# First products and attention of a Strassen-style fp32 trunk: the third weight pair is prepared by GpSimd, its loads are queued last, and several waits move

### What is the reference?

```python
h = rms_norm(x, pre_norm[0])                      # x: (1, 4096, 1024) f32
proj = h @ w_in_a[0]                              # 1024 -> 3*1024 + 1536 + 512
b_gate, c_gate, u = split(proj[..., :3072], 3)
z = c_gate * u
mix = b_gate * (conv_w[0]*z[t-2] + conv_w[1]*z[t-1] + conv_w[2]*z[t])
gate, q = proj[..., 3072:4608], proj[..., 4608:]
kv = rms_norm(mem, mem_g) @ w_mem_kv[0]           # mem: (1, 256, 1024)
k, v = split(kv, 2)                               # 4 heads of 128
mem_o = softmax(q @ k.T * 128**-0.5) @ v
y = (concat([mix, mem_o]) * silu(gate)) @ w_out[0]
out = x + rms_norm(y, post_norm[0])
```

### What does the change do?

The weights of the third pair are loaded behind all token loads. Its sums (R5, R6, R3, R7) and the low halves of R1, R5, R6 and R3 are made by GpSimd (`first_sum`, `first_split`), no longer by VectorE; ScalarE makes its high halves later. The load of the gains moves from ScalarE's queue to the head of SyncE's, that of X11 of the second pair behind the first four token pieces. The first four groups of `multiply_first` start on the high halves alone and wait for the low halves afterwards. The second `spread` comes two matmul groups later and writes another bank. In the last round the transposition waits for each quarter of the probabilities, the gating of the attention output (`gate`) moves to the end of an earlier step, and one evacuation of ScalarE moves behind the attention's copies. Left out of the diff here: one offset rounded up to 64 bytes, later steps for some loads and stores of memory weights and queries, and the splits of the first two key/value blocks placed after the previous block's evacuation.

```diff
...
@@ -313,7 +314,7 @@
         bank_x = psum[:, 2, :]
         bank_b = psum[:, 3, :]
         rs_kept = nc.dram_tensor("rs_kept", [NT + 1, T], f32, kind="Internal").ap()
-        spread_rs = [psum[:, 4, :], psum[:, 5, :]]
+        spread_rs = [psum[:, 1, :], psum[:, 5, :]]
         kv_out = psum[:, 5, 0:NM]
         v_out = psum[:, 6:8, :]
         scores = psum[:, 4:6, :].rearrange("p a (b m) -> p (a b) m", b=2)
@@ -661,27 +662,28 @@
             def load_first_row(tile, c):
                 sp.dma_start(first_row(tile, c), rows_of(tile, c)).then_inc(first_row_dma[tile][c], 16)
 
+            sp.dma_start(gains[:], in_gains).then_inc(gains_dma, 16)
             for n in range(HK):
                 load_first_x(0, n)
+            load_raw(1, X11)
             for p in range(DIRECT):
                 load_raw(p, X21)
             load_first_x(0, 4)
             load_raw(0, X12)
-            for x in (X21, X22, X11):
-                load_raw(DIRECT, x)
             load_first_x(0, 5)
             load_raw(1, X12)
             for c in range(SUB):
                 load_first_row(1, c)
             load_raw(0, X22)
             load_first_x(1, 0)
+            load_raw(1, X22)
             load_first_x(1, 1)
-            load_raw(1, X22)
-            load_raw(DIRECT, X12)
             for c in range(SUB):
                 load_first_row(0, c)
             load_first_x(1, 2)
             load_first_x(1, 3)
+            for x in (X11, X21, X22, X12):
+                load_raw(DIRECT, x)
             for p, r in ORDER[:UNITS0]:
                 keep_unit(p, r)
                 if r == R1 and p < PAIRS - 1:
...
@@ -811,6 +813,42 @@
                                pattern=[[-1, P]], channel_multiplier=1).then_inc(consts_set, 1)
             pool.dma_start(conv_w[:], conv).then_inc(taps_dma, 16)
 
+            def first_sum(r):
+                x11, x21, x22, x12 = [raw(DIRECT, x) for x in (X11, X21, X22, X12)]
+                if r == R5:
+                    raw_landed(pool, DIRECT, X21)
+                    raw_landed(pool, DIRECT, X22)
+                    args = st_w[:, 0, :], x21, x22, ALU.add
+                elif r == R6:
+                    raw_landed(pool, DIRECT, X11)
+                    pool.wait_ge(w_sum, 1)
+                    args = st_w[:, 1, :], st_w[:, 0, :], x11, ALU.subtract
+                elif r == R3:
+                    raw_landed(pool, DIRECT, X12)
+                    pool.wait_ge(w_lo, 2)
+                    pool.wait_ge(w_sum, 2)
+                    args = st_w[:, 0, :], x12, st_w[:, 1, :], ALU.subtract
+                else:
+                    pool.wait_ge(w_lo, 3)
+                    pool.wait_ge(w_sum, 3)
+                    args = st_w[:, 1, :], x11, x21, ALU.subtract
+                pool.tensor_tensor(*args).then_inc(w_sum, 1)
+
+            def first_split(r):
+                u = UNIT_OF[DIRECT, r]
+                pool.wait_ge(w_hi, BUILT[u] + 1)
+                pool.tensor_tensor(slots[:, u % SLOTS, 1, :], unit_source(DIRECT, r), slots[:, u % SLOTS, 0, :].bitcast(f32),
+                                   ALU.subtract).then_inc(w_lo, 1)
+
+            first_sum(R5)
+            first_split(R1)
+            first_sum(R6)
+            first_split(R5)
+            first_split(R6)
+            first_sum(R3)
+            first_split(R3)
+            first_sum(R7)
+
             def load_row(tile, c):
 
                 if tile == 2 and c == 0:
...
@@ -1106,6 +1144,10 @@
                         dst = src if kind == "g" else mix[:, OF[r], :]
                     nc.scalar.activation(dst, src, ACT.Silu).then_inc(silu_done, 1)
 
+            def silu_later(p, r):
+
+                return kind_of(p) == "g" and r == R3
+
             def keys_values(b):
 
                 act.wait_ge(unit_done, KV_UNIT[b, 1] + 1)
...
@@ -1223,9 +1265,7 @@
                 nc.scalar.activation(dst, src, ACT.Silu).then_inc(silu_done, 1)
 
 
-            act.dma_start(gains[:], in_gains).then_inc(gains_dma, 16)
             act.dma_start(raw(0, X11), w_in[row_of(0), X11]).then_inc(raw_dma[PLACE[0, X11]], 16)
-            act.dma_start(raw(1, X11), w_in[row_of(1), X11]).then_inc(raw_dma[PLACE[1, X11]], 16)
             act.wait_ge(consts_set, 4)
             nc.scalar.activation(ysd[:, 0:1], eps[:], ACT.Sqrt)
             act.wait_ge(gains_dma, 16)
@@ -1239,12 +1279,9 @@
             raw_hi(4)
             raw_hi(5)
             first_unit_halves(0, X12)
-            unit_hi(DIRECT, R1)
-            unit_hi(DIRECT, R5)
             raw_hi(6)
             raw_hi(7)
             first_unit_halves(1, X12)
-            unit_hi(DIRECT, R6)
             for c in range(SUB):
                 square(1, c)
             root(1)
@@ -1252,20 +1289,23 @@
             first_unit_halves(1, X22)
             half_hi(R6, 0, Y12, 0)
             half_hi(R6, 1, Y12, 0)
+            first_copy(1)
             for c in range(SUB):
                 square(0, c)
             root(0)
-            first_copy(1)
             first_copy(3)
+            unit_hi(DIRECT, R1)
+            half_hi(R3, 0, Y22, HK)
             act.wait_ge(spread_done, 2)
             nc.scalar.activation(rs_wide[:], spread_rs[0], ACT.Copy).then_inc(first_wide, 1)
+            half_hi(R3, 1, Y22, HK)
+            unit_hi(DIRECT, R5)
             nc.scalar.activation(ysd[:, 0:1], eps[:], ACT.Silu)
-            half_hi(R3, 0, Y22, HK)
-            half_hi(R3, 1, Y22, HK)
-            unit_hi(DIRECT, R3)
             half_hi(R1, 0, Y11, 2 * HK)
             half_hi(R1, 1, Y11, 2 * HK)
+            unit_hi(DIRECT, R6)
             operand_hi(0, R5)
+            unit_hi(DIRECT, R3)
             first_silu(0)
             first_silu(2)
             first_silu(4)
@@ -1280,8 +1320,14 @@
                     if m + 1 == MACROS:
                         if step - 1 in KV_AT:
                             keys_values(KV_AT.index(step - 1))
+                        if step + 1 in KV_AT[:2]:
+                            for half in range(2):
+                                kv_hi(KV_AT.index(step + 1), half)
                         attention(step)
-                    evacuate(p, r)
+                        if step - 1 in TURN_AT and silu_later(p, r - 1):
+                            evacuate(p, r - 1)
+                    if m + 1 < MACROS or step not in TURN_AT or not silu_later(p, r):
+                        evacuate(p, r)
                     if p == DIRECT and r == R5:
                         operand_hi(0, R2)
                     ahead(m, step)
@@ -1496,6 +1542,8 @@
 
             def split_lo(u, src):
                 dve.wait_ge(w_hi, BUILT[u] + 1)
+                if BUILT[u] == SLOTS:
+                    dve.wait_ge(w_lo, SLOTS)
                 n = u - FIRST_OUT
                 hi, lo = [out_slots[n % OUT_SLOTS][:, h, :] if n >= 0 else slots[:, u % SLOTS, h, :] for h in range(2)]
                 nc.vector.tensor_tensor(lo, src, hi.bitcast(f32), ALU.subtract).then_inc(w_lo, 1)
@@ -1658,8 +1706,6 @@
                     if step == TURN_AT[n] + 1:
                         turned(n)
                 for n in range(HEADS):
-                    if step == WEIGH_AT[n] + 1:
-                        gate(n)
                     if step == SCORE_AT[n] + 1:
                         row_maxima(n)
                         if n + 1 < HEADS:
...
@@ -1747,44 +1793,36 @@
             raw_lo(4)
             raw_lo(5)
             first_unit_rest(0, X12)
-            weight_sum(DIRECT, R5)
-            split_lo(UNIT_OF[DIRECT, R1], unit_source(DIRECT, R1))
-            weight_sum(DIRECT, R6)
             raw_lo(6)
             raw_lo(7)
             first_unit_rest(1, X12)
-            split_lo(UNIT_OF[DIRECT, R5], unit_source(DIRECT, R5))
-            split_lo(UNIT_OF[DIRECT, R6], unit_source(DIRECT, R6))
             first_inverse(1)
             first_unit_rest(0, X22)
-            norm(1, 0)
-            norm(1, 1)
             first_unit_rest(1, X22)
-            norm(1, 2)
-            norm(1, 3)
+            for k in range(HK):
+                norm(1, k)
             half_lo(R6, 0, Y12, KT)
             half_lo(R6, 1, Y12, KT)
-            weight_sum(DIRECT, R3)
-            weight_sum(DIRECT, R7)
             first_inverse(0)
             for k in range(HK, KT):
                 norm(1, k)
-            for k in range(HK):
-                norm(0, k)
             half_lo(R3, 0, Y22, KT + 2)
+            norm(0, 0)
+            norm(0, 1)
             half_lo(R3, 1, Y22, KT + 2)
+            norm(0, 2)
+            norm(0, 3)
             token_sum(0, 0)
             dve.wait_ge(first_hop_hi, 14)
             nc.vector.tensor_tensor(hop_lo[:, R1, :, :], Y11, hop_hi[:, R1, :, :].bitcast(f32), ALU.subtract).then_inc(first_hop_lo, 1)
-            split_lo(UNIT_OF[DIRECT, R3], unit_source(DIRECT, R3))
             first_scale(0)
             operand_lo(0, R5)
             first_scale(2)
             token_sum(0, 1)
             norm(0, 4)
             norm(0, 5)
```

(67 more changed lines are left out.)

### What did one profiled run look like?

How to read it: one execution, slowest core, us unless ns; L and a number is a source line. 1 busy time by engine, 2 the same in 40 slices (tenths; PEclk the granted TensorE clock), 3 DMA queues, 4 the chain that set the end, 5 groups by cost and what they waited for, 6 DMA issues and landing times.

```text
span 2155.7 us, 27045 instructions
## 1 busy us (share of the span) xinstructions
PE 2144.3 (99%) x9768; PEld 1778.0 (82%) x9768; DVE 1217.5 (56%) x1841; ACT 753.3 (35%) x1330; POOL 221.3 (10%) x375
## 2 busy tenths in 40 slices
PE   9999999999999999999999999999999999999998
PEld 7888888888888888888888888888888888888887
DVE  7858777633335353354345337685764765566665
ACT  6544333411221342221223233545451633333333
POOL 0100000000000111111111000101010111111111
PEclk9999999999999999999999999999999999999999
DMA  7798777677876778998887766666668867666665
GB/s 273 278 333 300 284 269 273 243 244 245 266 232 215 281 260 286 332 314 289 288 248 252 248 227 192 218 202 214 198 212 307 341 236 254 239 228 234 236 234 186
DMA packets 223636, 550.41 MB, mean 255 GB/s; under 512 B 26848, under 2 KB 26864, under 8 KB 222608
## 3 DMA queue, kind: packets, MB, share of 16 engines
q1 hardware_dynamic: 186704, 415.84, 56.2%
q0 software_dynamic: 36368, 132.30, 18.0%
q10 hardware_dynamic: 432, 0.53, 0.1%
HBM read 404.90 MB, written 143.67 MB: 254 GB/s over the span
## 4 chain that ended last, share of the span: by engine, by line
PE 95%; DVE 2%; ACT 1%; issue 1%; DMA 1%; SPq 0%; DVEq 0%; ACTq 0%
PE banks L2008 22%; PE banks L2009 22%; PE banks L2013 22%; PE banks L1918 9%; PE banks L1922 9%; PE banks L1919 9%; PE banks L2067 1%; DMA x_in<-in_x_t 1%; ACT probs L1145 0%; DVE rmax L1629 0%; DVE pt_lo L1644 0%; DVE mix L1613 0%; SPq L606 0%; SPq L659 0%; ACT pt_hi L1153 0%
## 5 line engine op out<-in xcount | busy, mean ns | idle before, releaser
L2008 PE MATMUL banks<-hop_hi,slots 128*128 128x512 f32 x2144 | 836.1, 390 | 0.0
L2009 PE MATMUL banks<-hop_lo,slots 128*128 128x512 f32 x2144 | 834.7, 389 | 0.0
L2013 PE MATMUL banks<-hop_hi,slots 128*128 128x512 f32 x2144 | 573.1, 389 | 0.0
L2013 PEld LDWEIGHTS banks<-hop_hi,slots 128*128 128x128 f32 x2144 | 402.4, 188 | 83.7
L2008 PEld LDWEIGHTS banks<-hop_hi,slots 128*128 128x128 f32 x2144 | 402.7, 188 | 82.7 <-issue 0.5
L2009 PEld LDWEIGHTS banks<-hop_lo,slots 128*128 128x128 f32 x2144 | 402.5, 188 | 82.1
L1922 PE MATMUL banks<-hop_hi,out_slot 128*128 128x512 f32 x448 | 175.4, 392 | 0.0
L1918 PE MATMUL banks<-hop_hi,out_slot 128*128 128x512 f32 x448 | 175.2, 391 | 0.0
L1919 PE MATMUL banks<-hop_lo,out_slot 128*128 128x512 f32 x448 | 175.2, 391 | 0.0
L1558 DVE TENSOR_TENSOR u<-banks,u 128x512 f32<-128x512 f32 x54 | 37.3, 690 | 205.8 <-PE banks L2013 205.7
L1501 DVE TENSOR_TENSOR out_slot<-out_raws,out_slot 128x768 fp32r<-128x768 f32 x112 | 107.2, 957 | 81.3 <-ACT out_slot L1008 81.3
(11 more groups left out here) (211 smaller groups left out, 2763.9 us busy)
## 6 DMA issues: line engine op xcount, KB each, us to landing
slots<-w_split SPq DMA_DIRECT2D x812, 256.0 KB, 3.5
w_split<-slots SPq DMA_DIRECT2D x140, 512.0 KB, 3.6
mw_stream<-mw_kept SPq DMA_DIRECT2D x96, 512.0 KB, 4.7
out_raws<-g_kept POOLq DMA_DIRECT2D x60, 384.0 KB, 4.0
raws<-in_w_in SPq DMA_DIRECT2D x82, 256.0 KB, 5.0
g_kept<-mix POOLq DMA_DIRECT2D x64, 256.0 KB, 5.0
x_res<-in_x POOLq DMA_DIRECT2D x32, 512.0 KB, 5.9
out_x<-x_res POOLq DMA_DIRECT2D x31, 512.0 KB, 3.1
```

Of the source, the lines that this page charges most:

```text
L2008: nc.tensor.matmul(dst, w, y[0], start=k == 0 and r in (R1, R5, R2), stop=False, skip_group_check=True)
L2009: op = nc.tensor.matmul(dst, w, y[1], start=False, stop=False, skip_group_check=True)
L2013: op = nc.tensor.matmul(dst, unit(u)[1][:, k * P:(k + 1) * P], hop_hi[:, r, k, :], start=False, stop=k == HK - 1, skip_group_check=True)
```

### What were the times without the change?

| | |
|---|---|
| time, median of 3 | 2158.58 us (2158.26 to 2159.18) |
| time of the profiled execution | 2157.51 us |
| span of its profile | 2155.7 us |
| PE busy | 2144.3 us (99%), 9768 matmuls |
| DVE / ACT / POOL busy | 1217.5 us (56%) / 753.3 us (35%) / 221.3 us (10%) |
| granted TensorE clock of the span | 0.999 |
| chain that ended last | PE 95%, DVE 2%, ACT 1%, issue 1%, DMA 1% |

### What was expected?

TensorE was taken as the bound (busy 2144.3 of 2155.7 us), so only its waits could be won: 1.4 + 0.4 + 0.8 = 2.6 us, less 0.2 us, is 2.4 us. Forecast 2156.2 us, likely 2153.8 to 2159.0.

### Faster or slower?

The kernel needs nearly the same time, 0.21% more.

The changed kernel took 2162.16 us (median of 16 runs, 2160.11 to 2165.5) against 2157.92 us (2156.63 to 2159.18) of the kernel before, run beside it: a ratio of 1.0021, 95% interval 1.0014 to 1.0028. It is slower by about 4.2 us. The execution that the profile shows took 2163.82 us, 1.7 us above the median; its span is 2162.0 us. The runs of the changed kernel spread over 5.4 us, those of the kernel before over 2.6 us; why is not shown.

The account below looks back on a forecast made before the run.

Parts of the forecast that it names:

- The step that failed: VectorE, full from 35 to 68 us, may hand back some 0.2 us; GpSimd's eight operations, about 1.1 us each, end in time.
- the low half that it is spared: VectorE between 35 and 68 us: one low half of 0.68 us fewer to make.
- The wait of 1.4 us for the second spread: PE's wait for the second spread's diagonal: 1.4 us should go, through earlier tokens and a spread asked for 0.45 us later.
- the 1.5 us forecast: Second tile: squares and diagonal about 1.5 us sooner, as three weight loads of 0.65 us each no longer stand ahead.
- 0.4 us for the start: First matmuls: high-half products run while low halves are made, which gains 0.4 us.
- 0.8 us for the attention: Attention: finer waits and the earlier gate give perhaps 0.8 of the 1.4 us that PE waits there.
- The rival named: GpSimd needs about 4 us per operation, third pair's R3 some 5 us late, 2161 us; chance of slower 0.06.

### Why was the prediction wrong?

The prediction was 2156.2 us, 2.4 us less than the 2158.58 us that it started from, and slower was held to be unlikely (0.06). The kernel took 2162.16 us, 4.2 us more than the kernel before run beside it.

**Main cause: the work that was moved to the idle GpSimd stalled VectorE.** The step that failed took the eight operations as free for VectorE, and put 0.2 us on VectorE falling behind; VectorE's last token difference came 7.1 us later, and PE stood still for 6.7 us. The prediction priced GpSimd's operations by their own length (1.1 us or a little more; they take 1.26 to 1.35 us where VectorE holds them up least, and up to 3.35 us) and asked only whether they end in time. They did end in time. But while one runs, VectorE's operations with all operands in SBUF stand still, or GpSimd's stands still beside them. Row by row on VectorE's way to the operand that ScalarE waits for: the four diagonal operations 3.48 us instead of 0.87, four normalisations 4.9 instead of 2.8, one low half of 128x2048 3.40 instead of 2.28, another 2.78 instead of 2.28, one token difference 2.79 instead of 2.28. That is 6.8 us. With GpSimd's eight operations cut to 4 columns, everything else as changed, these rows were back at their old lengths and the kernel took 2156.61 us, where the kernel before, run beside it, took 2157.36 us: 0.8 us faster instead of 4.2 us slower, so the stalls cost 5.0 us. With eight such operations of 512 columns added to the kernel before, whose order stayed as it was, it took 2163.57 us instead of 2157.36.

The Trainium skill says in "SBUF — State Buffer", section "SBUF: two separate sides", that VectorE and GpSimd share a pair of ports as "an exclusive lock, not a bandwidth split", held for a whole instruction, for VectorE operations in a two-port mode or with two SBUF inputs (the latter only against a GpSimd operation that reads SBUF, as all eight here do). The traces agree in size and in kind: a diagonal operation of 0.28 us took up to 1.31 us, the length of one GpSimd operation (1.26 to 1.35 us); a GpSimd operation of 0.20 us took 2.25 us beside one of VectorE of 2.29 us; and a VectorE operation with one input in PSUM kept its 0.68 us. This rule would have been a rival of its own.

**Second cause: an order in VectorE's queue that was passed over.** The change also puts the low half of R6's operand (2.2 us) ahead of the last token difference. ScalarE waits in order for that difference before it evacuates the third pair's first product, and PE waits for the evacuation before R6. With the order alone put back, and GpSimd's operations as changed, the kernel took 2158.8 us, 1.4 us above those 2157.36 us instead of 4.2, so 2.8 us less; with GpSimd's operations cut to 4 columns the same step gave 3.7 us (2156.61 to 2152.95 us). There the new order cost more than the 2.2 us: VectorE also waited 1.0 us for ScalarE's high half of the operand before it could make the low half. Of VectorE's work in this stretch the prediction counted the low half that it is spared, and not the one that moved ahead.

**How both reach PE.** VectorE's token difference comes 7.1 us later: 6.8 us of stalls and 2.2 us of order, less 1.6 us since the diagonal began sooner and 0.6 us for a low half that VectorE no longer makes; 0.3 us is left over. In the kernel before PE had 0.7 us to spare there (evacuation done at 60.06 us, R6 due at 60.7 us), and PE now arrives 0.3 us earlier: so it waits 6.7 us. Behind that stop the granted clock was 0.50 for 12 matmuls, which cost 2.5 us more.

**The wait of 1.4 us for the second spread was to go.** The roots that the diagonal needs did come 1.6 us earlier (VectorE's reciprocal at 33.21 instead of 34.79 us), near the 1.5 us forecast; how much of it is owed to the three loads moved behind the tokens was not tested alone. The stall of the diagonal took it back: PE waited 1.7 us. With GpSimd's operations cut to 4 columns this wait was gone. One figure of the step was also wrong: the spread comes two steps of three matmuls later (not two of the groups of 12), which is 6 x 0.227 = 1.4 us, not 0.45 us.

**The other gains were right in kind and too small.** The prediction had 0.4 us for the start and 0.8 us for the attention. PE is 6 matmuls ahead at 35 us, but part of that is the wait that the kernel before has begun by then: the matmul that it starts at 34.15 us, its last before the spread, starts at 33.53 us in the changed kernel, so the start gave about 0.6 us. In the attention both waits, 1.4 us, are gone. With GpSimd's operations cut to 4 columns and the old order the kernel took 2152.95 us, 4.4 us less than before, so that the parts of the change that were forecast were worth nearly twice the 2.4 us; this run leaves out nearly all of the eight operations, and no run shows a kernel that does them elsewhere and keeps all of it.

**The rival named was the wrong one.** It had GpSimd need about 4 us for each operation and the third pair's R3 come some 5 us late. That gave 2161 us, near the measured time by chance. GpSimd's low half of R3 was there at 55.63 us, and PE, which comes to R3 at 63.4 us in the kernel before and not near 58 us, never waited for that or any other GpSimd result; ScalarE did once, 2.6 us, and then waited for VectorE anyway.

### What carries over to other kernels?

An idle engine is free only if it shares nothing with the busy one: before work is moved to GpSimd, look at what VectorE does in the same stretch, and count each of VectorE's operations with all operands in SBUF that will meet a GpSimd operation as longer by up to one such operation (0.5 to 1.1 us each here). Where one engine's queue is full and another waits for its results in order, a swap of two entries costs the full length of the one put ahead (2.2 us here), and also what that one waits for itself (1.0 us here). When a change has several parts, price the slack of the wait that they all feed (here 0.7 us) first.

### What was not expected of the hardware?

The stall works in both directions and takes no account of size: an operation of GpSimd on 4 columns, 0.20 us where nothing held it, took 2.25 us beside a VectorE operation of 2.29 us, and four VectorE operations of 0.28 us each took 3.48 us between three GpSimd operations. After a stop of 6.7 us PE ran 12 matmuls at 0.50 of the clock, and after one of 4.4 us, with the order put back, 10; after the stop of 2.9 us, with GpSimd's operations cut to 4 columns, the clock stayed at 1.00.
